# A Trainium2 kernel's opening, with the modulation summed chunk by chunk on VectorE

### Which function is being tuned?

```python
def first_block(x, c, ..., g_norm, w_mod, b_mod, w_in, ...):
    mod = silu(c) @ w_mod[0] + b_mod[0]            # [3072]
    shift, scale, gate = split(mod, 3)
    u = rms_norm(x, g_norm[0]) * (1 + scale) + shift
    x_r, z_r, q, k, v, z_a, g_r, g_a = split(u @ w_in[0], 8)
    ...
```

### What was edited?

Each of the eight modulation units now holds shift and scale of one chunk of 128 features, for all of `c`. For five chunks VectorE forms both as a product with `c` and a sum along the row (`tensor_tensor_reduce`); for chunks 0, 1 and 6 TensorE forms the scale. `c` is first spread over all partitions (`spread_row`). ScalarE then makes `full` and `feed_hi` of one chunk, VectorE `feed_lo`, and TensorE goes chunk by chunk over units 0 and 1 (chunks 0 to 3) and units 2 and 3 (chunks 4 to 7). `x` is loaded first. The angles for the rotary tables, which stood behind the opening, stand ahead of it, and the loads of `w_ax`, `bias1`, `bgate` and `pos_row` behind it. The diff, cut to its core (the code that is replaced is in the listing above):

```diff
...
+            def first_feed(c):
+
+                act.wait_ge(mod_done, c + 1)
+                act.wait_ge(x_turned, c // 2 + 1)
+                for dst in (full, feed_hi):
+                    ins = act.activation(dst[:, c, :], first_rows_out(c), ACT.Identity,
+                                         bias=mod[:, c:c + 1], scale=scale_g[:, c:c + 1])
+                ins.then_inc(chunk_made, 1)
...
+            act.wait_ge(row_spread, 1)
+            act.activation(c_row[:, :], acc[1][:, :], ACT.Copy).then_inc(row_copied, 1)
+            first_rows()
             hi()
+            first_feed(0)
+            first_feed(1)
             hi()
+            first_feed(2)
+            first_feed(3)
+            hi()
+            first_feed(4)
+            hi()
+            for c in (5, 6, 7):
+                first_feed(c)
...
-                if j == 0 and s:
+                if j == 0 and s > 8:
                     block1_sums(g - 1, 1)
...
+                if s == 7:
+                    block1_sums(0, 1)
...
+            for t in range(TOK):
+                sp.dma_start(h[:, t, :], io["x"][lanes(t), :]).then_inc(x_loaded[t], 16)
+            for kind, i in (("mod", 0), ("unit", 0), ("mod", 1), ("unit", 1), ("mod", 2), ("mod", 3), ("mod", 4),
+                            ("unit", 2), ("mod", 5), ("unit", 3), ("mod", 6), ("mod", 7)):
+                if kind == "mod":
+                    sp.dma_start(mod_home(i), io["units"][i]).then_inc(mod_loaded[i], 16)
+                else:
+                    sp.dma_start(raw[:, i, :], io["units"][N_MOD1 + i]).then_inc(loaded[i], 16)
+            for j in range(RING):
+                wait_rest(sp, j)
+                sp.dma_start(raw[:, j, :], io["units"][N_MOD1 + RING + j]).then_inc(loaded[j], 16)
+                if j == 1:
+                    sp.wait_ge(mod_done, KC)
+                    sp.dma_start(w_ax[:, :, :, :, :], io["w_ax"]).then_inc(block1_loaded, 16)
+                    sp.dma_start(bias1[:, :], io["bias1"]).then_inc(block1_loaded, 16)
+                    sp.dma_start(bgate[:, :], io["b_gate"].partition_broadcast(P)).then_inc(block1_loaded, 16)
+                    sp.dma_start(pos_row[:, :], io["pos_row"].partition_broadcast(P)).then_inc(block1_loaded, 16)
...
+            def first_scales(j):
+
+                src = mod_home(j)
+                dve.wait_ge(mod_loaded[j], 16)
+                for kind in range(2):
+                    f = KC * kind + j
+                    before = cols[:, COL["b_mod"] + f:COL["b_mod"] + f + 1]
+                    if kind and j in MOD_PE:
+                        dve.wait_ge(mod_columns, MOD_PE.index(j) + 1)
+                        mark(dve.tensor_tensor(mod[:, f:f + 1], mod_column_out(j), before, ALU.add))
+                    else:
+                        mark(dve.tensor_tensor_reduce(mod_junk[kind][:, :], src[:, D * kind:D * kind + D], c_row[:, :], 1.0,
+                                                      before, ALU.mult, ALU.add, mod[:, f:f + 1]))
+                settle()
+                dve.scalar_tensor_tensor(scale_g[:, j:j + 1], mod[:, KC + j:KC + j + 1], 1.0,
+                                         cols[:, COL["g_norm"] + j:COL["g_norm"] + j + 1], ALU.add, ALU.mult)\
+                    .then_inc(mod_done, 1)
+
+            def first_rest(c):
+
+                dve.wait_ge(chunk_made, c + 1)
+                dve.tensor_tensor(feed_lo[:, c, :], full[:, c, :], feed_hi[:, c, :].bitcast(F32), ALU.subtract)\
+                    .then_inc(first_fed, 1)
+
+            angles()
+            reduced(sin_t, 0.0)
+            n["rs"] += 1
+            r = next_rstd()
+            dve.tensor_scalar(xn[:, 1, :], h[:, 1, :], r, None, ALU.mult).then_inc(x_staged[1], 1)
+            dve.wait_ge(row_copied, 1)
+            first_scales(0)
+            lo()
+            first_rest(0)
+            first_scales(1)
+            first_rest(1)
+            first_scales(2)
+            lo()
+            first_scales(3)
+            first_rest(2)
+            first_rest(3)
+            first_scales(4)
+            first_rest(4)
+            lo()
+            first_scales(5)
+            first_scales(6)
+            lo()
+            first_rest(5)
+            first_scales(7)
+            first_rest(6)
+            first_rest(7)
...
+            def spread_row():
+
+                pe.wait_ge(c_ready, 1)
+                for r in range(KC):
+                    last = pe.matmul(acc[1][:, P * r:P * r + P], c_act[:, r:r + 1].to_broadcast([P, P]), ident[:, :],
                                      start=True, stop=True)
+                last.then_inc(row_spread, 1)
+
+            def mod_column(j):
+
+                if j == MOD_PE[0]:
+                    pe.wait_ge(row_copied, 1)
+                pe.wait_ge(mod_loaded[j], 16)
+                for r in range(KC):
+                    last = pe.matmul(mod_column_out(j), mod_home(j)[:, D + P * r:D + P * r + P], c_act[:, r:r + 1],
+                                     start=(r == 0), stop=(r == KC - 1))
                 last.then_inc(mod_columns, 1)
 
+            def first_turns(pair):
+
+                for t in range(TOK):
+                    if pair == 0:
+                        pe.wait_ge(x_staged[t], 1)
+                    for c in (2 * pair, 2 * pair + 1):
+                        last = pe.transpose(first_rows_out(c)[:, lanes(t)], xn[:, t, P * c:P * c + P], ident[:, :])
+                last.then_inc(x_turned, 1)
+
+            def first_part(u, c, t, rest):
+
+                s, k = u % RING, c % FIRST_PARTS
+                w, out = slice(BANK * k, BANK * k + BANK), acc[t][:, BANK * (u % 2):BANK * (u % 2) + BANK]
+                if rest:
+                    return pe.matmul(out, feed_hi[:, c, lanes(t)], wlo[:, s, w], start=False, stop=(c == KC - 1))
+                rounded(out, feed_hi[:, c, lanes(t)], feed_lo[:, c, lanes(t)], whi[:, s, w], c == 0)
+
+            def first_chunks(units, chunks_):
+
+                for c in chunks_:
+                    pe.wait_ge(first_fed, c + 1)
+                    for u in units:
+                        pe.wait_ge(hi_ready, u + 1)
+                        for t in range(TOK):
+                            first_part(u, c, t, False)
+
+            def first_rests(units, chunks_):
+
+                for u in units:
+                    pe.wait_ge(lo_ready, u + 1)
+                    for c in chunks_:
+                        for t in range(TOK):
+                            last = first_part(u, c, t, True)
+                    if c % FIRST_PARTS == FIRST_PARTS - 1:
+                        last.then_inc(unit_used, 1)
 
             pe.wait_ge(pads_ready, 1)
+            spread_row()
+            mod_column(0)
+            first_turns(0)
+            mod_column(1)
+            for pair in (1, 2, 3):
+                first_turns(pair)
+            first_chunks((0,), (0,))
+            first_chunks((0,), (1,))
+            first_rests((0,), (0, 1))
+            first_chunks((0,), (2,))
+            first_chunks((1,), (0, 1, 2))
+            first_rests((0,), (2,))
+            first_rests((1,), (0, 1, 2))
+            first_chunks((0, 1), (3,))
+            first_rests((0, 1), (3,))
+            first_chunks((2,), (4,))
+            mod_column(6)
+            first_rests((2,), (4,))
+            first_chunks((2, 3), (5,))
+            first_chunks((3,), (4,))
+            first_rests((2, 3), (5,))
+            first_rests((3,), (4,))
+            first_chunks((2, 3), (6,))
+            first_rests((2, 3), (6,))
+            pe.wait_ge(first_fed, KC)
             for t in range(TOK):
+                for u in (2, 3):
+                    first_part(u, KC - 1, t, False)
+                for u in (2, 3):
+                    last = first_part(u, KC - 1, t, True)
+                    if t:
+                        last.then_inc(unit_used, 1)
+                if t == 0:
+                    last.then_inc(first_sums, 1)
...
-    mods = w_mod[:, 0:2 * D].reshape(4, 2, P, 2, 2, BANK).transpose(4, 0, 2, 1, 3, 5).reshape(N_MOD1, P, UNIT)
+    shifts, scales = (w_mod[:, D * i:D * i + D].T.reshape(KC, P, D) for i in range(2))
+    scales = [w_mod[:, D + P * j:D + P * j + P].reshape(KC, P, P).transpose(1, 0, 2).reshape(P, D) if j in MOD_PE
+              else scales[j] for j in range(KC)]
+    mods = np.concatenate([shifts, np.stack(scales)], axis=2)
...
```

More of the change, by code:

```diff
@@ L86 @@
 MOD2_SLOT, MOD2_UNITS, GATEB_SLOT = 30, (33, 34, 35, 36), 74
-FIRST_ORDER = ((0, 0), (0, 1), (1, 0), (1, 1), (2, 0), (3, 0), (2, 1), (3, 1))
-MOD_PE = ((0, 2), (0,))
-MOD_DVE = ((1, 3, 4, 5, 6, 7), (1, 2, 3, 4, 5, 6, 7))
+FIRST_PARTS = KC // 2
+MOD_PE = (0, 1, 6)
+FIRST_TURNS_SLOT = 8
 EVEN_TURNS = ("q0 k0 q1 k1 f0 g0 p0 p4 p1 p5 f1 g1 p2 p6 p3 p7 s0 s1 h0 h1").split()
@@ L207, in build @@
         yat = sb("yat", [P, TOK, D])
-        mod_part = placed("mod_part", [P, 2 * D], F32, yat_at)
+        c_row = placed("c_row", [P, D], F32, yat_at)
         sz_at = base[0]
@@ L212, in build @@
```

(147 more changed lines are left out.)

### What did one profiled run look like?

One profiled execution on the slowest core, in us unless ns is written; L12 is line 12 of the kernel. 1 busy time (PEld: TensorE's weight loads), 2 busy tenths in 40 slices (PEclk: granted clock), 3 DMA queues, 4 the chain that ended last, 5 costly groups with the idle time before them and its releaser, 6 DMA issues.

```text
span 1420.0 us, 18171 instructions
## 1 busy us (share of the span) xinstructions
PE 1403.0 (99%) x7038; PEld 1185.3 (83%) x7038; DVE 959.5 (68%) x917; ACT 742.5 (52%) x785; POOL 74.4 (5%) x91
## 2 busy tenths in 40 slices
PE   7999999999999999999999999999999999999997
PEld 6888888888888888888888888888888878888886
DVE  6879686786775666776774686764864446677736
ACT  4774766545553557655543565553544445455534
POOL 0000000010000100110000010000202102000000
PEclk9999999999999999999999999999999999999999
DMA  9746444465555553454556474555453633654541
GB/s 393 303 152 273 178 174 173 162 230 217 185 182 203 197 196 119 149 213 173 180 197 225 153 275 153 194 190 225 177 208 119 233 122 140 231 178 177 210 176 45
DMA packets 40388, 272.62 MB, mean 192 GB/s; under 512 B 4609, under 2 KB 5505, under 8 KB 8706
## 3 DMA queue, kind: packets, MB, share of 16 engines
q1 hardware_dynamic: 36864, 261.65, 50.1%
q10 hardware_dynamic: 3458, 10.04, 2.3%
HBM read 270.62 MB, written 1.05 MB: 191 GB/s over the span
## 4 chain that ended last, share of the span: by engine, by line
PE 98%; DMA 1%; DVE 0%; ACT 0%; POOL 0%; issue 0%; SPq 0%; DVEq 0%; POOLq 0%; ACTq 0%
PE acc L2190 20%; PE acc L2191 20%; PE acc L2505 19%; PE acc L2202 10%; PE acc L2513 10%; PE acc L2228 10%; PE turn L2256 3%; DMA mod_raw<-in_units 1%; PE turn L2405 0%; PE aux L2792 0%; PE aux L2331 0%; PE aux L2664 0%; DVE mod_part L1355 0%; PE acc L2185 0%; PE acc L2184 0%; PE acc L2186 0%
## 5 line engine op out<-in xcount | busy, mean ns | idle before, releaser
L1236 DVE TENSOR_TENSOR wlo<-raw,whi 128x2048 fp32r<-128x2048 f32 x233 | 533.2, 2296 | 151.9 <-ACT whi L431 151.7
L431 ACT ACTIVATE whi<-raw 128x2048 fp32r<-128x2048 f32 x233 | 445.1, 1916 | 251.0 <-PE acc L2228 103.0
L2190 PE MATMUL acc<-whi,feeds 128*128 128x512 f32 (+1 forms) x872 | 347.2, 399 | 0.0
L2191 PE MATMUL acc<-whi,feeds 128*128 128x512 f32 (+1 forms) x872 | 338.8, 389 | 0.0
L2505 PE MATMUL acc<-feeds,whi 128*128 128x512 f32 x1152 | 276.2, 391 | 0.0
L2505 PEld LDWEIGHTS acc<-feeds,whi 128*128 128x128 f32 x1152 | 211.6, 188 | 41.5
L2190 PEld LDWEIGHTS acc<-whi,feeds 128*128 128x128 f32 x872 | 164.5, 189 | 35.5 <-issue 2.1
L2191 PEld LDWEIGHTS acc<-whi,feeds 128*128 128x128 f32 x872 | 164.6, 189 | 32.2 <-issue 0.7
L2202 PE MATMUL acc<-wlo,feeds 128*128 128x512 f32 x648 | 174.0, 390 | 0.0
L2513 PEld LDWEIGHTS acc<-feeds,wlo 128*128 128x128 f32 x1152 | 147.7, 191 | 5.6
L2513 PE MATMUL acc<-feeds,wlo 128*128 128x256 f32 x1152 | 149.4, 283 | 0.0
(11 more groups left out here) (367 smaller groups left out, 1217.5 us busy)
## 6 DMA issues: line engine op xcount, KB each, us to landing
raw<-in_units SPq DMA_DIRECT2D x237, 1024.0 KB, 4.8
mod_raw<-in_units SPq DMA_DIRECT2D x6, 1024.0 KB, 11.0
gpost<-in_norm_g ACTq DMA_DIRECT2D x8, 512.0 KB, 4.6
gpre<-in_norm_g ACTq DMA_DIRECT2D x6, 512.0 KB, 7.0
mod_more<-in_units SPq DMA_DIRECT2D x2, 1024.0 KB, 23.4
h<-in_x SPq DMA_DIRECT2D x2, 512.0 KB, 10.4
w_ax<-in_w_ax SPq DMA_DIRECT2D x1, 1024.0 KB, 26.2
bgate<-in_b_gate SPq DMA_DIRECT2D x1, 1024.0 KB, 27.5
```

Source lines behind the costliest of these rows:

```text
L431: act.activation(whi[:, u % RING, :], raw[:, u % RING, :], ACT.Copy).then_inc(hi_ready, 1)
L1236: dve.tensor_tensor(wlo[:, u % RING, :], raw[:, u % RING, :], whi[:, u % RING, :].bitcast(F32), ALU.subtract).then_inc(lo_ready, 1)
L2190: pe.matmul(out, xh, wh, start=first, stop=False)
L2191: pe.matmul(out, xl, wh, start=False, stop=False)
```

### What were the times without the change?

| what | value |
| --- | --- |
| median of 3 runs | 1421.7 us (1421.19 to 1421.71) |
| the profiled execution's own time | 1421.77 us |
| its span | 1420.0 us |
| TensorE busy with matmuls | 1403.0 us, 99% |
| VectorE busy | 959.5 us, 68% |
| ScalarE busy | 742.5 us, 52% |
| granted TensorE clock over the span | 0.998 |
| DMA busy share, 12 to 40 us | 1.00 to 1.04 |

### What was predicted before the run?

TensorE was taken to bound the opening: feed at 41.1 us plus 9.7 of matmuls and 0.8 of transposes starts group 1 at 51.6, 1.3 earlier; with half a microsecond of small waits, 1420.9 us, range 1417.5 to 1424.4.

### What happened to the run time?

The edit hardly moved the run time (+0.36%).

The changed kernel takes 1426.86 us (median of 7 runs, 1425.38 to 1427.53) against 1421.52 us for the kernel before: ratio 1.0036, 95% interval 1.0026 to 1.0045. It is 5.3 us slower. The profiled execution, the slowest of the seven, took 1427.53 us, with a span of 1425.6 us.

A forecast was written before the change was run, and what follows sets the result against it.

The forecast's parts named there:

- VectorE at work without rest from 19.0 us, and the feed of chunk 5 ready at 41.1 us: Opening, VectorE: busy from the third modulation unit's landing at 19.0 us, with 22.1 us of work up to chunk 5's feed.
- 22.1 us of work along VectorE: VectorE up to chunk 5's feed: nine products (11.8), three remainders (6.9), about 3.4 us of feeds, small steps and waits.
- an allowance for ScalarE: VectorE's chain in the opening: waits for ScalarE, counted with feeds and small steps at about 3.4 us together.
- 42 matmuls at 0.23 us, 9.7 us: TensorE behind chunk 5's feed: 42 of the 96 matmuls left, 0.23 us from start to start, ending at 50.8 us.
- the strongest way to the other side: TensorE at half rate when chunk 5 comes: eighteen or so of 42 matmuls at double spacing, 4 us; no separate chance.
- the predicted start of the next group (51.6): TensorE starts group 1 at 51.6 us, after eight transposes (0.8) moved ahead of it; 1.3 us earlier than before.
- The later loads should land in time: Loads behind the opening: the later loads of the gate weights should land in time; no size given.
- TensorE starts earlier: Opening: with sums over partitions taken off TensorE, its first full matmuls start near 16 us instead of about 25.

### Why was the prediction wrong?

**The measured outcome and its main cause.** The changed kernel takes 1426.86 us against 1421.52, and the cause lies in the order of VectorE's program at the end of the opening. The feed of chunk 5 (the piece of the rounded activations and their remainder with which TensorE could go on) stands behind the scales of chunk 6 and the remainder of unit 3. TensorE waits 2.41 us for it, until 44.62 us, and then runs about the first third of the 42 matmuls that are left at half clock (granted 0.50), so that the next group of weights starts 5.06 us later than before (57.95 against 52.89). With that feed put ahead of the scales of chunk 6, and units 6 and 7 loaded ahead of the other weights, the kernel took 1421.72 us, the time of the kernel before; with the loads alone put so, 1427.2 us. Most of the price is the half clock: with the loads put so, the old order, and unused matmuls that kept TensorE busy in its two waits, the kernel took 1422.59 us. The new order with the loads left as they were was not run.

**VectorE at work without rest from 19.0 us, and the feed of chunk 5 ready at 41.1 us: the step that failed.** I added up 22.1 us of work along VectorE, with an allowance for ScalarE, but none for a late start or for TensorE's column. VectorE came to chunk 2 only at 21.07, 2.1 us late: chunk 1 was still in hand, its feed having waited 1.09 us for ScalarE. From there to the end of chunk 5's feed it took 23.5 us, 1.4 us more than the sum; at chunk 6 it waited 1.47 us for a column that TensorE makes. The feed was ready at 44.57, 3.5 us late. The single prices were nearly right: a product took 1.20 us, where I had put 1.31. The wait for the column goes back to the half clock behind TensorE's first wait, the one for chunk 2: in an execution with only the loads reordered, in which the clock stayed at 1.00 there, VectorE did not wait for the column, made the feed of chunk 5 at 42.19 instead of 44.15, and the next group started at 55.39. With TensorE kept busy in its waits it did not wait there either.

**42 matmuls at 0.23 us, 9.7 us: too short by 2.8 us.** They took 12.53 us (44.62 to 57.15), because of the half clock behind the wait: 0.43 us from start to start up to about 50 us. I had named this as the strongest way to the other side, with 1424.6 us, but had counted it on a feed at 41.1 us. Both misses together, 6.3 us, are the distance from the predicted start of the next group (51.6) to the measured one (57.95). Behind the wait for chunk 5, of 1.92 to 2.49 us, the granted clock was 0.50 in all four traced kernels that kept it; it was 1.00 in those that took it away. With added matmuls that kept TensorE busy in its two waits, the granted clock behind them stayed at 1.00 and the next group started 4.5 us earlier; with the wait for chunk 5 taken away by the order, the clock stayed at 1.00 too. So this wait brings the half clock here; not every wait does, as the 3.20 us for chunk 2 with the clock at 1.00 behind it show. The Trainium skill, page "TensorE: Matmul & The Clock Gate", section "What's actually happening", states that the half rate is the default and that activity lifts it, with two levels only; the windows behind these waits agree with the two levels, at 0.50 and 1.00.

**"The later loads should land in time": true only because the opening was late.** In the changed kernel they cost nothing: moving units 6 and 7 ahead of them gave 1427.2 us. But with TensorE kept busy and the loads left where the change puts them, units 6 and 7 landed at 57.8 and 61.6 us, and nearly all of the 4.5 us went into waits behind the opening (1426.46 us). With both edits the kernel took 1422.59 us. Had the opening gone as I forecast, these loads would probably have taken much of the gain; that was not run.

**"TensorE starts earlier": right, and worth nothing.** The first full matmul came at 21.57 us, not near 16, and 3.6 us earlier than before. With the narrow column matmuls of the first two chunks taken from TensorE it came at 17.61, and the kernel took 1427.94 us, no less. An early start in front of a wait for the same feed only makes the wait longer.

**My first explanation was half wrong as well.** After the result I put the lateness down to how much VectorE has to do. With its sums cut to an eighth the kernel took 1422.49 us: most of the loss was gone, but not the 1415.8 that I expected came. VectorE then stood idle for chunk 6's load (2.14 us) and column (2.50 us) with the feed of chunk 5 behind them. The Trainium skill, same page, section "Architectural detail: the array is 16× 32×32, not 1× 128×128", says that VectorE keeps strictly to the order of its queue; the trace of that run agrees: ScalarE had made the inputs of chunk 5's feed at 36.8 us, and VectorE made the feed at 41.79, after the 2.50 us of waiting for the column and the remainder of unit 3.

### What carries over to other kernels?

An engine that works strictly in program order delivers no earlier than what stands ahead of it, and that may be a wait for a load or for another engine: walk its program item by item with the releaser of each, and put first what TensorE waits for, before adding up how much work there is. A wait of 2 to 4 us in front of TensorE can cost the wait and the half clock behind it. When an experiment brings a stage forward and the total stays, look for the next limit just behind the stage before calling the theory wrong: here neither keeping TensorE busy in its waits (1426.46 us) nor loading units 6 and 7 first (1427.2 us) did much alone, and both together gave 4.3 us.

### What was not expected of the hardware?

- TensorE went to half clock or not after nearly the same wait in the same place. In the changed kernel's profiled execution the clock was at 0.51 from 30.2 to 33.6 us, after a wait of 3.54 us; in that of the kernel with only the loads reordered it was 1.00 there, after 3.20 us, and the next group of weights started 2.6 us earlier (55.39 us). That execution took 1424.92 us, the other four of that kernel 1426.78 to 1427.24. What decides between the two was not tested.
- At the very start the clock that the profile shows is no guide: in the changed kernel's window 21.5 to 23.4 it reads 1.00, while the matmuls there last 0.63 us and follow each other at 0.43 us. The durations tell the rate.
- In the run with added matmuls the broadcast of `pos_row`, 128 KB, landed at 55.3 us, 1.9 us after `bgate` ahead of it (46.40 + 7.0 and 46.87 + 8.4, issue and time to landing). In the window 53 to 54 us all loads together moved 54 GB/s, in the windows from 55 us on over 410; unit 6 was queued behind it.
